# Which 24 of 32 gathered value rows TensorE adds up: rows 8 to 31 instead of three of every four

## The chip, the core and the metric

The kernel runs on one core of a Trainium2 chip. Such a core has TensorE (PE, matrix products), VectorE (DVE), ScalarE (ACT) and GpSimd (POOL), which work side by side on a shared on-chip memory, and SyncE (SP), which here only starts DMA transfers. The metric is the time of one execution on the device, in microseconds (us).

## The reference

Two transformer blocks run one after the other on 256 tokens of width 1024, each two layers deep. The change is in the second block's last part, a layer of very many small "experts", of which each token uses 128:

```python
def expert_block(args):
    tb, eb, gb = args
    act = jax.nn.gelu(jnp.einsum('td,ted->te', tb, expert_u[eb]).astype(jnp.float32), approximate=False)
    return jnp.einsum('te,ted->td', (gb * act).astype(tb.dtype), expert_v[eb])
```

For every token `tb`, the 128 numbers in `eb` name rows of two tables of 16384 x 1024 float32 numbers for each layer. With each row of `expert_u` the token forms a dot product. GELU of that, times a gate, is the weight with which the row of `expert_v` of the same number goes into the sum that is added to the token. The 128 numbers come from a search: 8 heads with two score lists of 128 each, the best 16 of each list, then the best 16 of their 256 sums, and a softmax over those as gates.

## The kernel before

A gather works on 128 tokens at once, one token in each partition: gather k brings the k-th chosen row of every token, 128 rows of 4 KB. A layer has 2 token tiles of 128 choices, and two tables, so 512 gathers. They are cut into 8 stages, four for each tile. A stage is 32 gathers of `expert_u` (the "key part" here) and then the 32 gathers of `expert_v` with the same choices (the "value part"). `g` numbers all 512 of a layer. In this text u0 to u31 and v0 to v31 are the gathers of a stage.

What each engine does in a stage:

- POOL issues the gathers in the order of `g` (L594). Each goes into one of 24 slots, taken in turn (`slot_of`). The last value part of a layer uses 16 slots only (`LENT_UNTIL`), because the other 8 lie where the next layer's weights go. Before every fourth gather POOL waits until the old contents of the next four slots were used. It waits for a count of rows that DVE has used (`free_v`) and for a count of rows that PE has used (`free_p`). Before a stage's first gather it waits for that stage's choices (`picked`).
- DVE forms a dot product for each key row (L2029). When all 32 are there and ACT has applied GELU, one product (L2051) gives the 32 weights. The moment it is done is called W here. Then DVE adds its own share of the value rows, each by one instruction (L2059) that multiplies the row by its weight and adds it to `acc`. Between these instructions stands the search for the next stage's choices, in six pieces: one piece behind each of DVE's first six value rows (`next(parts, None)`). The last stage has no search.
- ACT makes, for each value row that PE is to take, a 128x128 diagonal matrix of the weights (L1469). There is room for 12 of them.
- PE multiplies this diagonal by the row (L1144), in two halves of 512 columns that add up in PSUM over all four stages of a tile. Its rows come in the order of `g`, and for each it waits until the row has landed and until the diagonal is there. After a tile's last row it adds `acc` (L1150).

Then DVE copies the sum out (L2016), and the next layer or the final norm follows.

`by_pe` says which gathers PE takes. The other engines' programs follow from it: the list of ACT's diagonals, DVE's `continue`, and both counts on which POOL waits.

```python
by_pe = [g // SPAN % 2 == 1 and g % 4 != 3 for g in range(TOTAL)]
...
if r % BATCH == 0 and row_before(g) is not None:
    last = max(row_before(h) for h in range(g, g + BATCH))
    if freed_v[last] > seen_v:
        seen_v = freed_v[last]
        pool.wait_ge(S["free_v"], me.at(seen_v, "free_v"))
```

`SPAN` is 32 and `BATCH` is 4. So DVE has v3, v7, v11 to v31, and PE has the others.

Of the kernel before, what the change touches and what calls it, by code (L numbers as in the profile page):

```python
# [103 lines left out]
def build(nc, A, out):  # L104

    ctx = ExitStack()
    with ctx:
# [178 lines left out]
        NSTAGE, SPAN = len(STAGES), PICKS // 4  # L286
        TOTAL, NP = 2 * LAT * PICKS, 12
# [2 lines left out]
        slot_of = [g % ROWS if g < LENT_UNTIL else (g - LENT_UNTIL) % SLOTS_OWN for g in range(TOTAL)]  # L290
        uses_of = [slot_of.count(s) for s in range(ROWS)]
        nth_use = [slot_of[:g + 1].count(slot_of[g]) for g in range(TOTAL)]
        by_pe = [g // SPAN % 2 == 1 and g % 4 != 3 for g in range(TOTAL)]
        freed_p = [sum(by_pe[:g + 1]) for g in range(TOTAL)]
        freed_v = [g + 1 - freed_p[g] for g in range(TOTAL)]

# [1810 lines left out]
```

## Time and profile before

| what | value |
|---|---|
| time, median of 3 runs | 3093.94 us (3081.36 to 3099.21) |
| the profiled execution, its own time | 3089.59 us |
| its span, first to last instruction | 3087.8 us |
| TensorE's granted clock, mean | 0.869 of full speed |
| PE matmul busy | 2284.6 us, 74% |
| DVE busy | 1959.3 us, 63% |
| POOL busy | 1079.8 us, 35% |
| moved by POOL's DMA queue | 543.74 MB, of it 1024 gathers of 0.52 MB |

The busy shares are means over parts with different limits. In the expert part the gathers run from 1399.03 to 2071.2 us in the first layer and from 2375.54 to 3060.2 us in the second; there PE is busy about half of the time and the DMA engines all of it. A time of a row below is counted from the start of the span.

### The profile page before, as it was taken

What the parts mean: (1) busy time and instruction counts of PE and PEld (TensorE: products, weight loads), DVE (VectorE), ACT (ScalarE), POOL (GpSimd) and SP (SyncE); (2) the same over time, 40 slices, a digit from 0 to 9 for tenths busy, and PEclk for the clock granted to TensorE, in tenths of its full rate; (3) what the DMA queues carried; (4) which work ended last, traced back from release to release, by engine and by line L of the source; (5) the groups of instructions that cost most, each with busy time, mean ns of one, the idle gap of its engine ahead of it and who ended that gap; (6) DMA issues with size and microseconds to landing.
All of it is one profiled execution on the core that took longest, in us unless ns stands there. A gap on an engine that the chain in (4) does not pass through costs nothing.

```text
span 3087.8 us, 31968 instructions
## 1 busy us (share of the span) xinstructions
PE 2284.6 (74%) x10871; PEld 1561.8 (51%) x10871; DVE 1959.3 (63%) x3942; ACT 792.2 (26%) x1449; POOL 1079.8 (35%) x1105
## 2 busy tenths in 40 slices
PE   6999799998979989984555655558988444455555
PEld 3555678986559978873222222227888121122222
DVE  2342656765437756467787777756557787777774
ACT  1141333432323335432101111115443111101111
POOL 2000000100000000006777777760001777777774
PEclk9999899998979999997777877779999677777777
DMA  8342577562314533337999999994334999999997
GB/s 247 108 171 77 189 278 269 195 208 97 116 55 164 191 129 110 110 137 286 408 406 407 403 406 406 401 376 168 130 115 137 350 407 367 401 408 405 400 403 306
DMA packets 263393, 798.60 MB, mean 259 GB/s; under 512 B 20809, under 2 KB 23065, under 8 KB 263232
## 3 DMA queue, kind: packets, MB, share of 16 engines
q0 software_dynamic: 151552, 543.74, 45.8%
q1 hardware_dynamic: 110736, 250.62, 22.8%
q10 hardware_dynamic: 944, 2.21, 0.2%
q8 instruction: 88, 1.44, 0.2%
q14 instruction: 73, 0.60, 0.1%
HBM read 794.64 MB, written 1.84 MB: 258 GB/s over the span
## 4 chain that ended last, share of the span: by engine, by line
PE 59%; POOL 15%; DVE 9%; issue 7%; DMA 5%; ACT 3%; DVEq 1%; ACTq 0%; POOLq 0%
PE bank L1144 15%; POOL big L594 10%; PE bank L651 9%; PE bank L879 8%; PE bank L896 8%; PE bank L943 7%; POOL ring L594 5%; PE bank L962 3%; DVE ring L2029 2%; DVE xn L2029 2%; DMA big<-in_expert_u,picks 1%; PE bank L671 1%; PE bank L792 1%; DMA ring<-in_w_ff 1%; DVEq L1480 1%
## 5 line engine op out<-in xcount | busy, mean ns | idle before, releaser
L1144 PE MATMUL bank<-big,hT 128*128 128x512 f32 x1104 | 505.5, 619 | 477.7 <-ACT hT L1469 477.7
L1144 PEld LDWEIGHTS bank<-big,hT 128*128 128x128 f32 x1104 | 218.9, 200 | 762.0 <-issue 761.7
L594 POOL DMA_INDIRECT big<-in_expert_u,picks x336 | 346.6, 1032 | 671.7 <-DVE picks L2009 563.7
L594 POOL DMA_INDIRECT big<-in_expert_v,picks x368 | 365.0, 992 | 112.2 <-issue 106.7
L1750 DVE TENSOR_TENSOR w_lo<-ring,w_hi 128x1024 fp32r<-128x1024 f32 x192 | 233.3, 1222 | 148.2 <-ACT w_hi L1314 147.0
L1144 PE MATMUL bank<-ring,hT 128*128 128x512 f32 x432 | 197.5, 615 | 160.7 <-ACT hT L1469 160.7
L1314 ACT ACTIVATE w_hi<-ring 128x1024 fp32r<-128x1024 f32 x192 | 201.4, 1059 | 323.1 <-PE bank L879 133.1
L651 PE MATMUL bank<-ring,hT 128*128 128x512 f32 (+1 forms) x608 | 237.9, 552 | 7.9 <-DVE hT L1564 4.5
L2059 DVE SCALAR_TENSOR_TENSOR xn<-big,dots,xn 128x1024 f32<-128x1024 f32 x92 | 118.4, 1287 | 191.0 <-DMA big<-in_expert_v,picks 190.6
L879 PE MATMUL bank<-h_hi,w_hi 128*128 128x256 f32 x768 | 221.1, 288 | 15.5 <-DVE w_lo L1750 15.5
L2029 DVE CUSTOM_DVE_ANT_0 xn<-big,gate 128x1024 f32<-128x1024 f32 x168 | 206.0, 1226 | 39.2 <-DMA big<-in_expert_u,picks 20.5
L1144 PEld LDWEIGHTS bank<-ring,hT 128*128 128x128 f32 x432 | 85.1, 198 | 270.8 <-issue 270.8
L879 PE MATMUL bank<-h_lo,w_hi 128*128 128x256 f32 x768 | 219.3, 286 | 0.0
L879 PE MATMUL bank<-h_hi,w_lo 128*128 128x256 f32 x768 | 219.2, 285 | 0.0
L2029 DVE CUSTOM_DVE_ANT_0 ring<-big,gate 128x1024 f32<-128x1024 f32 x168 | 205.7, 1224 | 13.6 <-DMA big<-in_expert_u,picks 13.0
L1790 DVE TENSOR_TENSOR w_lo<-ring,w_hi 128x1024 fp32r<-128x1024 f32 x104 | 126.3, 1224 | 132.1 <-ACT w_hi L1336 132.1
L1469 ACT ACTIVATE hT<-eye,dots 128x128 f32<-128x128 f32 x384 | 134.9, 394 | 267.8 <-PE bank L1144 249.7
L594 POOL DMA_INDIRECT ring<-in_expert_u,picks x176 | 179.2, 1018 | 54.3 <-issue 51.5
L1460 ACT ACTIVATE dots<-dots 128x32 f32<-128x32 f32 x16 | 3.7, 229 | 755.2 <-DVEq L1480 755.2
L651 PEld LDWEIGHTS bank<-ring,hT 128*128 128x128 f32 x608 | 115.7, 192 | 123.9 <-issue 111.9
L879 PEld LDWEIGHTS bank<-h_hi,w_hi 128*128 128x128 f32 x768 | 149.4, 195 | 27.5 <-issue 23.6
L594 POOL DMA_INDIRECT ring<-in_expert_v,picks x144 | 145.6, 1011 | 43.9 <-issue 42.7
(297 smaller groups left out, 4891.7 us busy)
## 6 DMA issues: line engine op xcount, KB each, us to landing
ring<-in_w_ff SPq DMA_DIRECT2D x48, 2048.0 KB, 8.4
ring<-in_w_in SPq DMA_DIRECT2D x26, 2048.0 KB, 7.9
ring<-in_w_mod SPq DMA_DIRECT2D x24, 2048.0 KB, 12.1
ring<-in_w_query SPq DMA_DIRECT2D x8, 2048.0 KB, 8.0
ring<-in_w_out SPq DMA_DIRECT2D x6, 2048.0 KB, 8.0
big<-in_expert_v,picks POOLq DMA_INDIRECT x368, 6.6
big<-in_expert_u,picks POOLq DMA_INDIRECT x336, 6.5
ring<-in_w_diff_o SPq DMA_DIRECT2D x2, 2048.0 KB, 8.4
```

The costliest lines, as they stand in the source:

```text
L594: pool.indirect_dma_start(out=expert[slot_of[g]], out_offset=None, in_=tables[value], in_offset=bass.IndirectOffsetOnAxis(ap=picks[:, t, k ...
L651: last = nc.tensor.matmul(o, lhs[k], rhs[k], start=k == 0, stop=k == n - 1)
L879: last = nc.tensor.matmul(o[:, 0:SEQ], w, h, start=n == 0, stop=n == len(pairs) - 1)
L896: last = nc.tensor.matmul(o[:, :], h[a], w[b], start=c == i == n == 0, stop=c == 7 and i == 3 and n == 2)
L943: last = nc.tensor.matmul(o[:, 0:SEQ], w[:, at], h[:, k, :], start=n == 0, stop=n == 3 * KD - 1)
L1144: last = nc.tensor.matmul(outs[half][:, :], diag[:, (freed_p[g] - 1) % NP, :], expert[slot_of[g]][:, half * CH:(half + 1) * CH], start=Fal ...
L1314: nc.scalar.activation(shaped(w_hi[:, m % 4, :], kind), quarter(ring[:, chunk % SLOTS, :], kind, i), ACT.Copy).then_inc(hi_ready, 1)
L1469: nc.scalar.activation(diag[:, (n - 1) % NP, :], eye[:, :], ACT.Copy, scale=dots[:, t, c * SPAN + r:c * SPAN + r + 1]).then_inc(S["diag_re ...
L1750: v.tensor_tensor(shaped(w_lo[:, i, :], kind), quarter(ring[:, slot, :], kind, i), shaped(w_hi[:, i, :], kind), ALU.subtract).then_inc(lo_ ...
L1790: v.tensor_tensor(as_split(lo, kind), raw_of(m), as_split(hi, kind), ALU.subtract).then_inc(S["lo2"], 1)
L2029: v.tensor_tensor_reduce(out=junk[r % 2], in0=expert[slot_of[g]], in1=ttok[:, t, :], scale=1.0, scalar=0.0, op0=ALU.mult, op1=ALU.add, acc ...
L2059: v.scalar_tensor_tensor(acc, expert[slot_of[g]], dots[:, t, c * SPAN + r:c * SPAN + r + 1], acc, ALU.mult, ALU.add).then_inc(S["free_v"], 1)
```

## The change

It alters which value rows of a stage are DVE's and which PE's. The counts stay 8 and 24.

```diff
@@ -290,7 +290,7 @@
-        by_pe = [g // SPAN % 2 == 1 and g % 4 != 3 for g in range(TOTAL)]
+        by_pe = [g // SPAN % 2 == 1 and g % SPAN >= SPAN // 4 for g in range(TOTAL)]
         freed_p = [sum(by_pe[:g + 1]) for g in range(TOTAL)]
         freed_v = [g + 1 - freed_p[g] for g in range(TOTAL)]
```

DVE now has v0 to v7 and PE v8 to v31. The rows below show how the instructions stand, with the semaphores that each waits for.

PE at the start of a layer's last value part. `row_in0` is raised when the row in slot 0 has landed, and in this part v0 lies in slot 0, v8 in slot 8. Of before:

```order
L1144 MATMUL bank2<-big,hT 128x512 [waits diag_ready,row_in0]
L1144 MATMUL bank3<-big,hT 128x512
L1144 MATMUL bank2<-big,hT 128x512 [waits diag_ready,row_in1]
...
L1144 MATMUL bank2<-big,hT 128x512 [waits diag_ready,row_in2]
...
L1144 MATMUL bank2<-big,hT 128x512 [waits diag_ready,row_in4]
...
L1144 MATMUL bank2<-big,hT 128x512 [waits diag_ready,row_in5]
```

The same place now:

```order
L1144 MATMUL bank2<-big,hT 128x512 [waits diag_ready,row_in8]
L1144 MATMUL bank3<-big,hT 128x512
L1144 MATMUL bank2<-big,hT 128x512 [waits diag_ready,row_in9]
...
L1144 MATMUL bank2<-big,hT 128x512 [waits diag_ready,row_in10]
...
L1144 MATMUL bank2<-big,hT 128x512 [waits diag_ready,row_in11]
...
L1144 MATMUL bank2<-big,hT 128x512 [waits diag_ready,row_in12]
```

PE's first row of the part was v0 and is v8. The 24 rows behind one another are as many as before, and L1150 still follows the last.

DVE in the value part of the second stage (v0 lies in slot 0 there too), with the first two pieces of the search (L1954 to L1976):

```order
 L2051 TENSOR_TENSOR dots<-dots,gates 128x32 [waits acted]
-L2059 SCALAR_TENSOR_TENSOR xn<-big,dots,xn 128x1024 [waits row_in3]
+L2059 SCALAR_TENSOR_TENSOR xn<-big,dots,xn 128x1024 [waits row_in0]
 L1954 MAX ring<-ring 128x8 [waits emptied_sc]
...
-L2059 SCALAR_TENSOR_TENSOR xn<-big,dots,xn 128x1024 [waits row_in7]
+L2059 SCALAR_TENSOR_TENSOR xn<-big,dots,xn 128x1024 [waits row_in1]
 L1962 MAX ring<-ring 128x8 x4
 L1965 MAX_INDEX ring<-ring 128x8 x4
```

No instruction of DVE has another place. Each L2059 waits for an earlier gather, the second for v1 where it was v7.

POOL at the end of a stage that is not the last, and the beginning of the next one (the gathers v24 to v27, v28 to v31, u0 to u3). Of before:

```order
L594 DMA big<-in_expert_v,picks 128x1024 [waits free_v,free_p]
L594 DMA big<-in_expert_v,picks 128x1024 x3
L594 DMA big<-in_expert_v,picks 128x1024 [waits free_v,free_p]
L594 DMA big<-in_expert_v,picks 128x1024 x3
L594 DMA ring<-in_expert_u,picks 128x1024 [waits picked,free_v,free_p]
```

And now:

```order
L594 DMA big<-in_expert_v,picks 128x1024 [waits free_v]
L594 DMA big<-in_expert_v,picks 128x1024 x3
L594 DMA big<-in_expert_v,picks 128x1024 [waits free_v]
L594 DMA big<-in_expert_v,picks 128x1024 x3
L594 DMA ring<-in_expert_u,picks 128x1024 [waits picked,free_p]
```

These slots were last v0 to v3, v4 to v7 and v8 to v11. A group of four now waits for one engine, where it waited for both.

## Rows read from the trace of the kernel before

**Rows 1.** windows: one whole stage; us, then busy us by engine, clock, DMA share, GB/s.

```profile
1580.00:1663.00 83.00, 44.35 (x99) 19.29 (x98) 64.68 (x142) 11.46 (x28) 63.65 (x64) 0.75 1.02 404
```

**Rows 2.** waits of the whole span: who <- whom, us in total, times, longest.

```profile
POOL big L594 <- DVE picks L2009: 565.9, 11, 281.2
POOL big L594 <- issue: 204.3, 670, 0.3
```

**Rows 3.** timeline of POOL over a stage: start, us, what, idle before it.

```profile
1573.76 0.94 POOL L594 DMA_INDIRECT big<-in_expert_u,picks  x1 [0.31 <-issue]
...
1615.22 1.01 POOL L594 DMA_INDIRECT ring<-in_expert_v,picks  x1 [0.31 <-issue]
...
1650.65 0.94 POOL L594 DMA_INDIRECT ring<-in_expert_v,picks  x1 [0.30 <-issue]
...
1656.99 0.94 POOL L594 DMA_INDIRECT big<-in_expert_u,picks  x1 [0.31 <-issue]
```

**Rows 4.** line 594, the gathers: ns min/median/max, first and last start.

```profile
L594 POOL DMA_INDIRECT big<-in_expert_v,picks x368: 937/940/1985, 1449.7 to 3059.3; - x184
```

**Rows 5.** timeline of DVE in that stage's value part.

```profile
1622.69 0.19 DVE L2051 TENSOR_TENSOR dots<-dots,gates 128x32 f32<-128x32 f32 x1
...
1657.29 1.28 DVE L2059 SCALAR_TENSOR_TENSOR xn<-ring,dots,xn 128x1024 f32<-128x1024 f32 x1 [1.76 <-DMA ring<-in_expert_v,picks]
```

**Rows 6.** waits of DVE from 1622.9 to 1657.4.

```profile
DVE xn L2059 <- DMA ring<-in_expert_v,picks: 5.0, 3, 2.7
DVE xn L2059 <- DMA big<-in_expert_v,picks: 4.7, 4, 2.2
```

**Rows 7.** timeline, the value part with the least room: DVE, then POOL's 28th gather.

```profile
2778.46 0.13 DVE L2051 TENSOR_TENSOR dots<-dots,gates 128x32 f32<-128x32 f32 x1
...
2804.22 0.94 POOL L594 DMA_INDIRECT big<-in_expert_v,picks  x1 [0.30 <-issue]
```

**Rows 8.** timeline, last value part of the first layer: POOL, then DVE.

```profile
2040.09 0.94 POOL L594 DMA_INDIRECT big<-in_expert_v,picks  x1 [0.31 <-issue]
...
2043.97 0.94 POOL L594 DMA_INDIRECT big<-in_expert_v,picks  x1 [0.30 <-issue]
...
2051.39 1.28 DVE L2059 SCALAR_TENSOR_TENSOR xn<-big,dots,xn 128x1024 f32<-128x1024 f32 x1 [3.84 <-DMA big<-in_expert_v,picks]
```

**Rows 9.** chain of waits (start, us, what) across the end of the first layer.

```profile
2038.20 44.46 PE bank L1144 x96
...
2097.64 23.27 PE bank L943 x192
```

**Rows 10.** timeline beside it: ACT and DVE at the next layer's weights.

```profile
2088.99 1.06 ACT L1336 ACTIVATE w_hi<-ring 128x1024 fp32r<-128x1024 f32 x1 [26.50 <-DMA ring<-in_w_in]
...
2093.79 1.22 DVE L1790 TENSOR_TENSOR w_lo<-ring,w_hi 128x1024 fp32r<-128x1024 f32 x1
```

**Rows 11.** timeline, last value part of the second layer: POOL, then DVE.

```profile
3028.50 0.94 POOL L594 DMA_INDIRECT big<-in_expert_v,picks  x1 [0.30 <-issue]
3029.74 0.94 POOL L594 DMA_INDIRECT big<-in_expert_v,picks  x1 [0.30 <-issue]
...
3055.38 0.94 POOL L594 DMA_INDIRECT big<-in_expert_v,picks  x1 [0.30 <-issue]
...
3035.14 1.29 DVE L2059 SCALAR_TENSOR_TENSOR xn<-big,dots,xn 128x1024 f32<-128x1024 f32 x1 [3.86 <-DMA big<-in_expert_v,picks]
...
3065.75 1.28 DVE L2059 SCALAR_TENSOR_TENSOR xn<-big,dots,xn 128x1024 f32<-128x1024 f32 x1 [3.73 <-DMA big<-in_expert_v,picks]
```

**Rows 12.** chain of waits at the end of the program.

```profile
3027.86 42.86 PE bank L1144 x96
3070.72 1.73 PE bank L1150 x4
```

**Rows 13.** windows of PE from the start of both last value parts.

```profile
2038.20:2044.80 6.60, 6.60 (x9) 0.54 1.03 408
3027.86:3031.20 3.34, 3.34 (x5) 0.57 1.03 407
```

## The prediction, made before the changed kernel ran

> **What bounds the kernel now.** I read the windows first. In a whole stage of the expert part [rows 1] the DMA engines' share is 1.02 at 404 GB/s, while PE is busy 44.35 of 83 us and DVE 64.68. So no compute engine fills a stage. Then the waits: who stops POOL? The large total behind `picks` (565.9 us) is two waits of 281 us, one for each layer, in which the first choices don't exist yet. That leaves under 4 us for the other 9 times, and 670 times the idle time before a gather is 0.3 us with no releaser [rows 2]. So POOL practically never waits for a slot or for a search. The timeline of POOL says the same: from u0 to the next stage's u0 it takes 1656.99 - 1573.76 = 83.2 us [rows 3], which is 64 gathers at 1.30 us, one call of 0.94 us and 0.3 us after another, some of them longer (up to 1.9 us) [rows 4]. Within a stage the gathers set the pace, and it doesn't matter which engine adds up which row, so long as each slot is free in time.
>
> At two places this is not so: the end of each layer. There the chain of waits leaves POOL and goes over DVE's last dot products to PE: 44.46 us in the first layer [rows 9], 42.86 us in the second [rows 12], 24 value rows in one unbroken run. PE starts just after W, because v0 has landed by then. The last row, v31, lands at 3065.75 [rows 11], PE ends its 24 rows at 3070.72 [rows 12]. So PE is the last at the end of a layer, by a run that starts with its first row and never starves: 42.86 / 24 = 1.79 us for a row, against a landing every 1.28 us (v7 to v28 are 21 gathers in 3055.38 - 3028.50 = 26.88 us [rows 11]).
>
> **The change part by part.** Nothing is added or removed: 8 rows on DVE at 1.28 us and 24 on PE at 1.79 us, as before. Three things move.
>
> *PE's first row is v8, not v0.* In the 14 parts that aren't a layer's last this moves PE by about 8.5 us, and there is room for it. PE would end near W + 8.5 + 44.5 = W + 53. Its last slots (v28 to v31) are wanted by u20 of the next stage, 24 gathers after v28, and v28 is called about 28.7 us after W (1650.65 + 0.94 - 1622.88; [rows 3, 5]), so at W + 28.7 + 24 x 1.28 = W + 59. Room 6 us, cost nothing. ACT makes its last diagonals later too, and the gates of the next stage behind them, but those are wanted a whole stage later.
>
> In the two last parts it is on the path. v8 can't be used before it has landed.
> - First layer: v8 is called at 2040.09. v11 is called at 2043.97 and DVE, which waits for it, starts on it at 2051.39 [rows 8], so a gather takes 7.42 us here and v8 lands at 2047.51. PE started at 2038.20 [rows 9]. Shift 9.3 us.
> - Second layer: v7 is called at 3028.50 and lands at 3035.14, 6.64 us. v8 is called at 3029.74 [rows 11] and lands at 3036.38. PE started at 3027.86 [rows 12]. Shift 8.5 us.
>
> From there PE has the same 24 rows. It doesn't starve, as 1.79 us is more than 1.28. Its slots don't bind either: v28 needs v12 to v15, and PE, 8 rows on, has used v15 by 3036.38 + 8 x 1.79, some 2 us more for the slow start, 3052.7; POOL comes to v28 at 3055.38 [rows 11]. So the end moves by the whole shift. The slow start: TensorE's granted clock is about half (0.54 for 6.6 us, 0.57 for 3.3 us [rows 13]), that is near the 1.2 GHz level after its rest, and then 2.4 GHz. Rows in that time take about double, so it costs 3.3 and 1.7 us, which is the difference of 44.46 and 42.86. PE rests longer now but was already at the lower level, so I leave both as they are. Bounds: the first tail could draw the short one (-1.6 us), the second the long one (+1.6).
>
> Does the first layer's shift reach the end? The next layer's weights land at 2088.99 (ACT starts on them then), DVE's first split of them stands at 2093.79 [rows 10], and the first product starts at 2097.64 [rows 9]. The weights are ready first; what is waited for is x, which comes by way of PE's sum. So yes, all 9.3.
>
> *DVE's rows come early, with the search between them.* DVE adds v0 to v7 from W on. W is 1622.69 + 0.19 = 1622.88, and before it started its seventh row at 1657.29, 34.4 us later [rows 5], of which it waited 5.0 + 4.7 = 9.7 us for landings [rows 6]. The six rows and the whole search are thus 24.7 us of work. All of v0 to v7 land ahead of their turn now, so I take the waits as gone. With two more rows v7 is used at W + 24.7 + 2.6 = W + 27.3. The search ends some 7 us sooner, which POOL doesn't need.
>
> *POOL's wait ahead of v28.* The slots of v28 to v31 held v4 to v7, all DVE's. Before, v7 was DVE's second row. Now it is the eighth, used at W + 27.3. What is queued behind this wait is every later gather. POOL gets there when v27 is called: W + 28.7 in the stage shown [rows 3, 5], room 1.4 us. The least room of the 14 parts: W is 2778.46 + 0.13 and v27 is called by 2804.22 + 0.94 [rows 7], that is W + 26.6, 0.7 us too early. One other has 26.8, and all the rest 27.5 or more. If both are paid in full that is 1.2 us; if the DMA engines have enough queued, nothing. I take 1.0, near the full price.
>
> A rule bears on that choice. The trace has a gather every 1.30 us with the DMA engines' share at 1.02 [rows 1, 3], which reads as DMA engines that are full, with work queued. The Trainium skill (DMA: Bandwidth & Descriptors, Anatomy of one DMA — SWDGE (gpsimd) path) fits such a transfer as about 2.0 us fixed plus the bytes over 436 GB/s. An estimate by that page is 1.20 us of moving for 0.52 MB, less than POOL's 1.28, so POOL's calls and not the DMA engines would be the bound and every stall of POOL would be paid in full, 1.2 us. By the trace's share it would be nearer 0. The sum hardly changes.
>
> Sum: 9.3 + 8.5 + 1.0 = 18.8 us. On the profiled execution's own 3089.59 that gives 3108.4. Its time is 4.3 us under the median of the runs shown, so on the median it is 3093.94 + 18.8 = 3112.7, about 3113 us, 0.6% slower. The likeliest case's own range is 3106 to 3119: the clock's 1.6 to either side, the stall's 0 to 3, and some 2 to 3 for how a median falls.
>
> **The rivals.**
> - *POOL stalls in every stage.* If a row of DVE right behind a piece of search costs more than I read (some 0.3 us at each of seven joints, 2 us), v7 is used at W + 29.3, against a typical W + 28.3. That is 1 us in each of 14 parts, 14 us more: 3127. For it: the room is small, 1.4 us where I looked. Against it: the waits taken away are read from rows, and DVE shows no other gap.
> - *The first tail is hidden.* If the weights of the second layer were what the first product waits for, 9.3 us would go: 3103. Against it: they are there 8.6 us before the product starts.
> - *Not slower.* This one is a single mechanism in POOL's calls. At 1.28 us 64 gathers are 81.9 us, but a stage takes 83.2 [rows 3]; the difference is in a long call or two [rows 4]. If these come from DVE's search, whose late pieces now run earlier and where POOL's calls are less disturbed, up to 14 x 1.3 = 18 us comes back and the result is 3095. It decides from about 4 us on, where the result is within what can be measured. For it: the excess is there in every stage. Against it: the work of DVE is only moved, and long calls stand in key parts too, where there is no search.
> - *The share doesn't matter in the tail*, because v31 on DVE was the last thing: no. DVE ended it at 3065.75 + 1.28, PE 3.7 us later [rows 11, 12].
>
> **How the numbers follow.** The forecast has 0.62, stalls in every stage 0.12, the hidden first tail 0.08, the not-slower case 0.10, and 0.08 is for something I don't see, to both sides. About 0.5% (15.5 us, up to 3109.4) is what a measurement of this kernel can tell from no change, and the forecast lies only 3 us beyond that, so of its 0.62 I give 0.15 to "same". Slower: 0.47 + 0.12 + 0.05 = 0.64. Same: 0.15 + 0.08 + 0.08 + 0.02 = 0.33. Faster: 0.03, from what is left of the not-slower case and the unseen. The range from 3097 to 3126 leaves out most of the not-slower case and half of the stalls.
>
> **What would show it.** In the trace of the changed kernel: PE's first row in each last value part starts some 9 us after the weights (L2051) and not 0.6, and its run of 24 rows is again 43 to 44.5 us, so v31 is long there when PE takes it. DVE's eight rows there end about 11 us after W. In other parts DVE's eighth row ends near W + 27.3, and u0 to u0 stays 83.2 us. A gap of POOL ahead of v28 of 1 us or more in most stages would be the first rival; a stage of 82 us the third. If both tails' shift is there and the time isn't up by 15 to 22 us, something gave it back in the stages, and I was wrong that the gathers can't go faster.

## The result: 1.1% slower, about 19 us of it in the two tails

The changed kernel takes 3119.54 us (median of 4 runs, 3118.92 to 3131.09). The kernel before, run again beside it, takes 3090.08 us. The ratio is 1.0106, with a 95% interval from 1.0077 to 1.0135: between 24 and 42 us more. (Here and below the ratio is an estimate over the single runs with its interval, and not the quotient of the two medians, which is 1.0095 here. Executions that fell into the chip's slow state are left out of ratios.) The two profiled executions are 29.7 us apart in their spans (3117.5 against 3087.8). 3113 us was forecast.

### The profile after

The windows of a whole stage, which answer to [rows 1] (busy us of PE, its weight loads, DVE, ACT and POOL, then the granted clock, DMA share and GB/s), of the changed kernel:

```profile
1581.00:1664.00 83.00, 42.55 (x94) 18.43 (x93) 65.05 (x141) 9.97 (x27) 63.94 (x63) 0.75 1.01 394
```

DVE, PE and POOL are about as busy as before. The gathers bring 394 GB/s, where it was 404. The waits of the changed kernel, to set beside [rows 2]:

```profile
POOL big L594 <- DVE picks L2009: 564.0, 2, 283.4
POOL big L594 <- issue: 208.0, 682, 0.3
PE bank L1144 <- DMA big<-in_expert_v,picks: 399.0, 10, 41.9
```

POOL waits for `picks` twice only, once in each layer. Apart from 3.6 and 4.0 us ahead of each layer's u8, where it waited 2.9 and 3.8 before, it waits for no slot, and there is no gap ahead of v28. PE's idle time between two value parts, some 40 us, now ends with a landing (v8's) in all 16. POOL's timeline over the stage that answers to [rows 3], u0, v0 and the next u0, of the changed kernel:

```profile
1581.15 0.94 POOL L594 DMA_INDIRECT big<-in_expert_u,picks  x1 [0.30 <-issue]
...
1622.76 1.00 POOL L594 DMA_INDIRECT ring<-in_expert_v,picks  x1 [0.30 <-issue]
...
1665.80 0.94 POOL L594 DMA_INDIRECT big<-in_expert_u,picks  x1 [0.30 <-issue]
```

u0 to u0 is 1665.80 - 1581.15 = 84.6 us, where it was 83.2. This is the part of the result that I hadn't forecast. Since no row shows a new wait, the calls themselves must have become longer.

The ends of the two layers, of the chain of waits of the changed kernel (start, us, what), to set beside [rows 9] and [rows 12]:

```profile
2065.36 44.50 PE bank L1144 x96
```

```profile
3056.68 43.78 PE bank L1144 x96
3100.46 1.73 PE bank L1150 x4
```

And DVE around W in the last value part:

```profile
3047.33 0.19 DVE L2051 TENSOR_TENSOR dots<-dots,gates 128x32 f32<-128x32 f32 x1
3047.64 10.92 DVE L2059 SCALAR_TENSOR_TENSOR xn<-big,dots,xn 128x1024 f32<-128x1024 f32 x8
```

W is 3047.33 + 0.19 = 3047.52. DVE's eight rows follow in one run of 10.92 us. PE starts at 3056.68, which is 9.2 us after W, where it was 0.6 (3027.86 after a W of 3027.25), and then needs 43.78 us. In the first layer PE starts 10.1 us after W and needs 44.50.

### Where the 29.7 us are

Taken from the starts of u0, of W and of PE's run in each kernel's profiled execution:

| stretch | before | changed | difference |
|---|---|---|---|
| first layer, u0 of stage 0 to u0 of stage 7 | 589.5 | 607.8 | +18.3 |
| first layer, last stage's u0 to W | 49.0 | 48.3 | -0.8 |
| first layer, W to PE's start | 0.6 | 10.1 | +9.5 |
| first layer, PE's run | 44.5 | 44.5 | 0 |
| second layer, u0 of stage 0 to u0 of stage 7 | 602.3 | 596.0 | -6.3 |
| second layer, last stage's u0 to W | 49.4 | 48.8 | -0.6 |
| second layer, W to PE's start | 0.6 | 9.2 | +8.6 |
| second layer, PE's run | 42.9 | 43.8 | +0.9 |

The tails are 19.0 us. The stages are 12.0 us with a very uneven share. Most stages are alike: 11 of the 14 in each kernel (without the first of each layer and one long one) take 82.1 to 83.8 us before and 83.4 to 84.9 us now, 1.0 us more in the mean. But each of the two executions also has one long stage, and it isn't the same one: before it was the third of the second layer (89.9 us), now the seventh of the first (88.3 us). That alone moves a single execution by 4 to 7 us, and the comparison of profiles has to be made without it.

### The profile page after: what moved, and what is told of

Same layout as the page of the kernel before. It is cut to its first block, busy times and chain, and to the rows that moved or that the text cites. A ratio compares the mean times of both kernels' runs of the same rounds, so it can differ in the third digit from the quotient of the medians.

```text
span 3117.5 us, 31848 instructions
## 1 busy us (share of the span) xinstructions
PE 2284.8 (73%) x10871; PEld 1561.6 (50%) x10871; DVE 1963.3 (63%) x3942; ACT 792.5 (25%) x1449; POOL 1091.7 (35%) x1105
## 4 chain that ended last, share of the span: by engine, by line
PE 59%; POOL 19%; issue 8%; DVE 5%; DMA 5%; ACT 2%; DVEq 1%; ACTq 0%; POOLq 0%
PE bank L1144 15%; POOL big L594 13%; PE bank L651 9%; PE bank L879 8%; PE bank L896 8%; PE bank L943 7%; POOL ring L594 6%; PE bank L962 3%; DMA big<-in_expert_v,picks 2%; PE bank L671 1%; PE bank L792 1%; DMA ring<-in_w_ff 1%; DMA ring<-in_expert_v,picks 1%; DVEq L1480 1%; PE bank L800 1%
## 5 line engine op out<-in xcount | busy, mean ns | idle before, releaser
L1144 PE MATMUL bank<-big,hT 128*128 128x512 f32 x1088 | 492.9, 615 | 399.0 <-DMA big<-in_expert_v,picks 399.0
L594 POOL DMA_INDIRECT big<-in_expert_u,picks x336 | 342.9, 1021 | 672.7 <-DVE picks L2009 564.0
L594 POOL DMA_INDIRECT big<-in_expert_v,picks x368 | 377.5, 1026 | 112.2 <-issue 108.9
L1144 PE MATMUL bank<-ring,hT 128*128 128x512 f32 x448 | 208.5, 626 | 268.8 <-DMA ring<-in_expert_v,picks 268.8
L2029 DVE CUSTOM_DVE_ANT_0 xn<-big,gate 128x1024 f32<-128x1024 f32 x168 | 205.9, 1226 | 144.2 <-DMA big<-in_expert_u,picks 125.7
L2029 DVE CUSTOM_DVE_ANT_0 ring<-big,gate 128x1024 f32<-128x1024 f32 x168 | 205.9, 1225 | 11.2 <-DMA big<-in_expert_u,picks 10.4
L2029 DVE CUSTOM_DVE_ANT_0 xn<-ring,gate 128x1024 f32<-128x1024 f32 x88 | 107.9, 1226 | 100.4 <-DMA ring<-in_expert_u,picks 90.5
```

What stands on the lines that cost most here:

```text
L594: pool.indirect_dma_start(out=expert[slot_of[g]], out_offset=None, in_=tables[value], in_offset=bass.IndirectOffsetOnAxis(ap=picks[:, t, k ...
L1144: last = nc.tensor.matmul(outs[half][:, :], diag[:, (freed_p[g] - 1) % NP, :], expert[slot_of[g]][:, half * CH:(half + 1) * CH], start=Fal ...
L2029: v.tensor_tensor_reduce(out=junk[r % 2], in0=expert[slot_of[g]], in1=ttok[:, t, :], scale=1.0, scalar=0.0, op0=ALU.mult, op1=ALU.add, acc ...
```

## What holds POOL's calls

I listed which calls were longer than 0.94 us. In every regular stage of the changed kernel three long ones stand at the same gathers: v10 at about 1.85 us, v13 at 1.72 and v22 at 1.39 (or all three one gather off, where W comes sooner or later). Here is one value part of the changed kernel, the DVE instructions L2059 first:

```profile
2550.08 1.28 DVE L2059 SCALAR_TENSOR_TENSOR xn<-big,dots,xn 128x1024 f32<-128x1024 f32 x1
...
2554.59 1.29 DVE L2059 SCALAR_TENSOR_TENSOR xn<-big,dots,xn 128x1024 f32<-128x1024 f32 x1
...
2566.78 1.29 DVE L2059 SCALAR_TENSOR_TENSOR xn<-big,dots,xn 128x1024 f32<-128x1024 f32 x1
```

The three POOL calls there:

```profile
2550.32 1.85 POOL L594 DMA_INDIRECT big<-in_expert_v,picks  x1 [0.30 <-issue]
...
2554.97 1.72 POOL L594 DMA_INDIRECT big<-in_expert_v,picks  x1 [0.30 <-issue]
...
2567.49 1.39 POOL L594 DMA_INDIRECT ring<-in_expert_v,picks  x1 [0.31 <-issue]
```

The first call ends at 2550.32 + 1.85 = 2552.17, which is 0.81 us after L2059 ended (2550.08 + 1.28 = 2551.36). The second ends at 2556.69 and its L2059 at 2555.87: 0.82. The third ends at 2568.88, its L2059 at 2568.07: 0.81. A normal call is 0.94 us. So these calls were held until L2059 was over, and needed 0.81 us more from there. The traces of the two kernels and of the first three runs below have 539 calls that begin between 0.12 and 1.14 us after an L2059 has begun, and every one of them ends 0.81 to 0.83 us after it. The 53 that begin within its first 0.09 us last 0.94 us, as if L2059 weren't there. The other way round nothing shows: L2059 takes 1.28 us also where a call was under way when it began. The kernel before has the same rule in its rows. L2059 in the stage of [rows 3]:

```profile
1647.00 1.28 DVE L2059 SCALAR_TENSOR_TENSOR xn<-big,dots,xn 128x1024 f32<-128x1024 f32 x1 [0.82 <-DMA big<-in_expert_v,picks]
...
1652.10 1.28 DVE L2059 SCALAR_TENSOR_TENSOR xn<-big,dots,xn 128x1024 f32<-128x1024 f32 x1 [2.24 <-DMA big<-in_expert_v,picks]
```

and POOL's calls:

```profile
1647.29 1.81 POOL L594 DMA_INDIRECT ring<-in_expert_v,picks  x1 [0.30 <-issue]
...
1651.89 0.94 POOL L594 DMA_INDIRECT ring<-in_expert_v,picks  x1 [0.30 <-issue]
1653.14 1.06 POOL L594 DMA_INDIRECT ring<-in_expert_v,picks  x1 [0.30 <-issue]
```

1647.29 + 1.81 = 1649.10 is 0.82 us after L2059's end at 1648.28. The call at 1651.89 had 0.21 us before L2059 started and isn't touched. The call after it, at 1653.14, had 0.24 us of L2059 left and lasts 1.06 us. So before the change one L2059 usually cost POOL 0.12 us: it started when its row landed, and landings keep step with POOL's calls. After the change the landing no longer sets its start. It comes in a series that starts at W, with a piece of search between two rows, and in that series it is under way when the calls of v10, v13 and v22 begin.

Added over all 1024 calls, the time above 0.94 us is 75 us before and 87 us now, 12 us more. The stages were 12.0 us longer in the table.

The Trainium skill (SBUF — State Buffer, SBUF: two separate sides) states this as a lock: DVE and GpSimd share a pair of ports, which is taken for a whole instruction by a DVE operation with two SBUF inputs, against a GpSimd operation that reads SBUF. The row and `acc` are two SBUF inputs, and a gather reads its row numbers from SBUF. The trace agrees in that a held call ends 0.81 us after L2059's end, wherever in it the call began after the first 0.1 us. The prediction's sum has no term for it, since DVE's work was the same before and after. What changed was its place in time relative to the calls.

The dot products of the key part (L2029) have two SBUF inputs too. From the long stage of the kernel before:

```profile
2569.22 1.23 DVE L2029 CUSTOM_DVE_ANT_0 ring<-big,gate 128x1024 f32<-128x1024 f32 x1 [0.25 <-DMA big<-in_expert_u,picks]
```

```profile
2570.08 1.18 POOL L594 DMA_INDIRECT ring<-in_expert_u,picks  x1 [0.30 <-issue]
```

2570.08 + 1.18 = 2571.26, 0.81 us after 2570.45. In the key part of a regular stage this costs 0.5 to 2.3 us, and in that of a long one 5.0 and 5.7. Some of the search's instructions hold calls as well, but little: 3.0 us in all in the value parts of each kernel.

**The theory**, then: 19 us of the result are PE's late start in the tails, the rest is that DVE's instructions with two SBUF inputs hold more of POOL's calls. The rivals: the longer stages are chance; they come from POOL waiting for slots; they come from the search's instructions; the calls aren't the bound, and what they lose is made up by the DMA queue.

## The experiments

All comparisons are with the kernel before, run beside them on the same chip. Its own runs spread by 1% or so, so a ratio's interval is 0.25 to 0.4% to either side, and the profiles have to tell the smaller things apart. A profile is a single execution, so its own long stages have to be kept out of the comparison. The words "gather span" stand for the time from a layer's first gather call to its last: 671.2 and 683.7 us in the kernel before, 688.2 and 676.8 in the changed one.

### The tails alone (e1_tail_only)

```diff
-by_pe = [g // SPAN % 2 == 1 and g % 4 != 3 for g in range(TOTAL)]
+by_pe = [g // SPAN % 2 == 1 and (g % SPAN >= SPAN // 4 if g >= TOTAL - SPAN else g % 4 != 3) for g in range(TOTAL)]
```

> The new split (v0 to v7 on DVE) only in each layer's last value part, the old one (every fourth) in the other 14. Tail theory: PE starts at v8's landing, 9.2 to 9.5 us after W, so both tails end 9.5 us later: 19 us more than before, and a stage stays at about 83 us from u0 to u0. Rival (all of the 29.7 us between the two profiled spans sits in the tails' consequences): 30 us more. Rival (the tails are hidden in part): under 10 us.

Measured: 3108.63 us, ratio 1.0093 (1.0062 to 1.0124), 19 to 38 us more. In its profile PE starts 9.1 and 9.2 us after W in the two tails. The gather spans add up to 1355.4 us, where they were 1354.9, and the time of POOL's calls above 0.94 us adds up to 74 us, where it was 75. Ten regular stages take 82.1 to 84.1 us and there are no long calls at v10, v13 and v22; but it has a stage of 85.8 and one of 88.9 us. So the tails cost at least the 19 us of the theory, and the time alone doesn't exclude even the rival's 30. The profile puts the cost at the tails and not at the stages.

### The other 14 parts alone (e2_stages_only)

The same line with the two rules exchanged.

> The new split in the 14 value parts that are not a layer's last, the old one in the two last. Hold theory (a gather that POOL calls while DVE's L2059 runs is held until that instruction ends, and lasts 0.81 us more from there): three calls of each value part, those of v10, v13 and v22, last 1.85, 1.72 and 1.39 us as in the changed kernel, a stage takes about 84 us instead of 83, 14 us more than before in all (10 to 18), ratio about 1.005. Rival (the longer stages of the profiled execution were chance, and only the tails count): no difference from before, ratio 1.000. Rival (POOL waits for slots ahead of v28): gaps of POOL over 0.35 us ahead of v28.

Measured: 3102.43 us, ratio 1.0057 (1.0023 to 1.0092), 7 to 28 us more. The calls over 1.2 us in one value part of this kernel, from POOL's timeline:

```profile
2539.82 1.86 POOL L594 DMA_INDIRECT big<-in_expert_v,picks  x1 [0.31 <-issue]
2544.47 1.72 POOL L594 DMA_INDIRECT big<-in_expert_v,picks  x1 [0.31 <-issue]
2556.99 1.38 POOL L594 DMA_INDIRECT ring<-in_expert_v,picks  x1 [0.31 <-issue]
```

They are those of v10, v13 and v22, and three such calls are there in all 14 parts (in some one gather off). The time above 0.94 us is 85 us in all, near the changed kernel's 87. Regular stages take 83.5 to 85.1 us. No gap of POOL is over 0.35 us except those ahead of a layer's u0 and u8, which all the kernels have. Chance and slots are out. Both halves of the change cost something, and 0.93% and 0.57% are more together than the 1.06% of the change, but within the intervals.

### DVE's rows first, then the whole search (e3_rows_first)

```diff
                         flush()
-                        next(parts, None)
                     for _ in parts:
                         pass
```

> The new split everywhere, but DVE adds its eight rows one behind the other and does the whole search for the next stage after them. PE and the slots are as in the changed kernel, so the tails cost 19 us. Hold theory: the calls fall in step with L2059 as in the last value part of the changed kernel, eight calls of 1.07 us, 1.0 us of holds for a part instead of 2.5: a stage 1.4 us shorter than in the changed kernel, 14 x 1.4 = 20 us under it, about 10 us over before. Rival (the long calls come from the search's instructions): the long calls stay, only at other gathers, and the time is that of the changed kernel, 30 us over before. Rival (chance): 19 us over before.

Measured: 3108.48 us, ratio 1.0072 (1.0036 to 1.0109). DVE's run of eight rows in this kernel:

```profile
2545.40 10.92 DVE L2059 SCALAR_TENSOR_TENSOR xn<-big,dots,xn 128x1024 f32<-128x1024 f32 x8
```

and some of POOL's calls beside it:

```profile
2546.54 0.95 POOL L594 DMA_INDIRECT big<-in_expert_v,picks  x1 [0.31 <-issue]
2547.80 1.07 POOL L594 DMA_INDIRECT big<-in_expert_v,picks  x1 [0.30 <-issue]
2549.17 1.07 POOL L594 DMA_INDIRECT big<-in_expert_v,picks  x1 [0.30 <-issue]
```

The calls at v10, v13 and v22 are normal. In their place six to eight calls beside the run last 1.07 us each: with 0.3 us between them they fall into L2059's own step of 1.37 us. Ten regular stages take 82.4 to 83.7 us, 1.1 us less in the mean than in the changed kernel, and there are a stage of 85.9 and one of 86.9. The search's instructions stand closer together here than ever, and the three long calls are gone, so they weren't the cause of those. They do hold calls, one of about 1.2 us behind v23 among them, 8.6 us in all against 3.0 in the changed kernel. The time doesn't bear the theory out: by the ratio it is 22 us over before (11 to 34), above the forecast 10. The interval holds chance's 19 and the other rival's 30. What settles this point is the trace.

### DVE's sum in PSUM, new split (e4_psum_after)

```diff
-    v.memset(acc, 0.0)
+    v.memset(pair[:, :], 0.0)
...
-    v.scalar_tensor_tensor(acc, expert[slot_of[g]], dots[:, t, c * SPAN + r:c * SPAN + r + 1], acc,
+    v.scalar_tensor_tensor(pair[:, :], expert[slot_of[g]], dots[:, t, c * SPAN + r:c * SPAN + r + 1], pair[:, :],
...
     if c == 3:
         flush()
+        v.tensor_copy(acc, pair[:, :])
+        flush()
```

`pair` is the PSUM of banks 4 and 5, which nothing else uses there.

> The new split everywhere, with DVE's sum kept in PSUM: L2059 reads one operand from SBUF (the row) and one from PSUM, and writes PSUM. A copy to SBUF stands at the end of each tile, where DVE is idle. Hold theory, if the hold needs both operands in SBUF: no call of the value parts is long beside L2059, 2.5 us less for a stage than in the changed kernel (35 us in all), so about 5 us under before, with the tails' 19 us still in it. Rival (any long DVE instruction holds POOL): as the changed kernel, 30 us over before. Rival (chance): 19 us over before.

Measured: 3108.36 us, ratio 1.0106 (1.0066 to 1.0145). The expected 35 us under the changed kernel didn't come: its ratio is the same 1.0106. The time alone is that of the rival, by which any long DVE instruction holds POOL. The trace decides against that rival. The instruction itself, with its least, median and longest duration in ns:

```profile
L2065 DVE SCALAR_TENSOR_TENSOR pair<-big,dots,pair x96: 1287/1289/1291, 1459.0 to 3043.3; 128x1024 f32<-128x1024 f32 x96
```

It takes the same 1.29 us, and of the 128 of them not one holds a call: in no value part does a long call end 0.81 us after it, though 80 calls begin well inside one. So the hold is gone when the sum is in PSUM. Here an operand and the output were moved together; the run on the key part below moves the operand alone. What came in its place, from POOL's timeline (v27 and v28 of one part):

```profile
2556.32 0.94 POOL L597 DMA_INDIRECT big<-in_expert_v,picks  x1 [0.30 <-issue]
2558.90 0.94 POOL L597 DMA_INDIRECT big<-in_expert_v,picks  x1 [1.64 <-DVE pair L2065]
```

POOL, no longer held, comes to v28 sooner, and now it does wait for v7's slot: it is idle for 1.1 or 1.6 us (0.3 us of it is usual) in 12 of 14 parts, 14 us of waiting in all. This is the wait that the prediction spoke of. Nine stages take 82.3 to 83.1 us, 1.3 us less in the mean than a regular one of the changed kernel (three others take 84.6 to 87.6), and the profiled execution's span is 13.5 us below it. Why the median of the runs shows nothing of that stays open.

### The same with the old split (e5_psum_before)

> The old split (every fourth row), with DVE's sum kept in PSUM. Hold theory, hold only for an instruction with two operands in SBUF: the holds of POOL's calls beside L2059, 1.7 us for a stage in the trace of before, are gone, 14 x 1.7 = 24 us less than before, ratio 0.992. Rival (the DMA engines and not POOL's calls are the bound, so that calls which get shorter bring nothing): no difference from before, a stage of 83 us.

Measured: 3083.93 us, ratio 0.9984 (0.9958 to 1.0011). No gain that can be told, where 24 us were forecast. The time that POOL's calls of the value parts last above 0.94 us fell from 29.9 to 11.2 us over both layers, and the gather spans became 672.7 and 670.8 us. The stages still take 81.9 to 83.7 us. Of the 18.7 us less of holds 12 came back as waits: POOL is now idle ahead of each stage's u0, 14.7 us in all above the usual 0.3, where it was 2.7. It isn't the rival as it was written, but it is close to it: something near 82 us a stage is there behind the held calls.

### The key part's operand in PSUM (e6_key_psum)

```diff
-v.tensor_tensor_reduce(out=junk[r % 2], in0=expert[slot_of[g]], in1=ttok[:, t, :], scale=1.0,
+v.tensor_tensor_reduce(out=junk[r % 2], in0=expert[slot_of[g]], in1=tok[:, :], scale=1.0,
```

with `tok` in banks 6 and 7, filled from `ttok` once for each tile.

> The old split, with the token tile that L2029 multiplies each key row by copied to PSUM, so that L2029 reads one operand from SBUF. Hold theory: calls of the key part (0.96 to 1.0 us each second one, and 1.3 to 2.0 us in the one stage in eight or so that takes 86 to 90 us) fall to 0.94. That is 1.1 us for a regular stage and 5 to 10 us for each of the one to three long ones and the two first ones: 30 us less than before (20 to 45). Rival (the long calls of key parts come from the DMA engines' queue, not from DVE): no difference, and the long stages stay.

Measured: 3075.43 us, ratio 0.9957 (0.9932 to 0.9982), 13 us less (6 to 21), where 30 (20 to 45) were forecast. And its runs lie close together: ten within 8.3 us, where 30 of the kernel before beside them lie within 40. The four kernels below that have the same change don't repeat this (their runs lie within 18 to 35 us), so it isn't shown as an effect of it. In the profile there is no stage of 85 us or more but the first of each layer. The excess of the key parts' calls fell from 44.7 to 12.9 us. One group of calls of line 594 in the kernel before (ns, least, median, longest):

```profile
L594 POOL DMA_INDIRECT ring<-in_expert_u,picks x176: 936/962/1836, 1426.3 to 3018.3; - x176
```

and the same calls in this one:

```profile
L596 POOL DMA_INDIRECT ring<-in_expert_u,picks x176: 936/937/1645, 1425.8 to 3000.7; - x176
```

Here L2029's counterpart still writes SBUF, and of 337 calls that begin well inside one none is held. So it is the second input in SBUF that matters, not the output. And the long stages that come and go are held calls in the key part: in those of the two kernels 21 and 18 of the 32 calls are over 0.97 us, and the next stage is regular again. Stages of 86 us or more, each layer's first left out, stand in five of the seven profiles with both of L2029's inputs in SBUF and in none of the five with one in PSUM.

### Both operands in PSUM (e7_both_psum)

> The old split, both changes of the two runs before it. Hold theory: every call 0.94 us, a stage 64 x 1.245 = 79.7 us if the DMA engines carry 421 GB/s, and every stage alike: 14 x 3.2 = 45 us less than before, some 15 us more in the first and long stages, 3030 us (3015 to 3050). Rival (the DMA engines are the next bound at about 411 GB/s, the rate at which the last value parts are served): a stage of 81.6 us, 3050 us. Rival (POOL's calls aren't the bound): 3085 us.

Measured: 3076.10 us, ratio 0.9960 (0.9929 to 0.9991): 12 us less (3 to 22), no more than the run before it, and far from the forecast 3030. Outside each layer's first stage there is not one long call in a key part, but a stage still takes 82.1 to 83.8 us. Here is where it goes, v31 and the next u0 of a stage in this kernel:

```profile
1643.46 0.94 POOL L597 DMA_INDIRECT ring<-in_expert_v,picks  x1 [0.30 <-issue]
1648.34 0.94 POOL L597 DMA_INDIRECT big<-in_expert_u,picks  x1 [3.94 <-DVE picks L2012]
```

POOL is idle for 3.94 us, 0.3 of it as always, and waits for the next choices. It does so at each stage's end, for 1.5 to 4.1 us. The search's last piece stands behind v23's landing, and a gather now takes 8.7 us to land in the median. The calls come faster than the DMA engines work, so the queue grows until POOL waits for what stands behind it. The time of all calls above 0.94 us is 7 us here, and what POOL waits within the layers is 42.

### Twelve rows for DVE in the tails (e8_both_tail12)

```diff
-by_pe = [g // SPAN % 2 == 1 and g % 4 != 3 for g in range(TOTAL)]
+by_pe = [g // SPAN % 2 == 1 and (g % 8 not in (2, 5, 7) if g >= TOTAL - SPAN else g % 4 != 3) for g in range(TOTAL)]
```

> As the run before it, and in each layer's last value part DVE takes 12 rows (the third, sixth and eighth of every eight) and PE 20. Tail theory: PE's run ends with v31's landing and no longer by its own length, 3.3 us sooner at each layer's end, 7 us less than the run before. Rival (the end of a layer is set by v31's landing anyway): no difference from the run before.

Measured: 3071.67 us, ratio 0.9940 (0.9909 to 0.9971). From the call of v31 to the start of PE's last products (L1150's counterpart) it is 12.8 and 12.6 us at the two tails, and it was 15.5 and 15.9 us in the run before: 6 us less in both together, 7 forecast. The medians differ by 4 us, which the intervals don't tell apart. In the profile a shorter run of PE does end a tail sooner.

### The two combined (e9_best_rows_first and e10_best_between)

Both have both operands in PSUM, the 12-row tails and the new split in the other 14 parts; the first also has the rows ahead of the search.

> Both operands in PSUM, DVE has v0 to v7 in the 14 parts that aren't a layer's last and adds them before the search, and 12 rows of every eight's third, sixth and eighth in the two last parts. In the run of both operands in PSUM alone POOL's calls are all 0.94 us but it waits 1.5 to 4.1 us for the next choices at each stage's end, since the search there ends behind v23's landing. Here the search ends about 28 us after W whatever lands, and v7's slot is free 11 us after W. Theory that POOL's calls are then the bound: 64 x 1.245 = 79.7 us for a stage, 14 x 3 = 42 us less than the run of both operands with 12 tail rows, 3030 us. Rival (the DMA engines are the bound at 400 to 411 GB/s, as their share of 1.02 says): a stage of 81.6 to 83 us with calls that get long from the queue, 0 to 14 us less than that run, 3058 to 3072 us.

> As the run beside it, but with the search's pieces between DVE's rows, as in the changed kernel. v7 is used 27.7 us after W, POOL comes to v28 26.8 us after W if its calls are 0.94 us, so there is a gap of 1.0 to 1.6 us ahead of v28 as in the run of the changed kernel with DVE's sum in PSUM. Theory that POOL's calls are the bound: 80.8 us for a stage, 15 us more than the run beside it. Rival (the DMA engines are the bound): no difference from the run beside it.

Measured: 3070.07 us, ratio 0.9936 (0.9912 to 0.9961), and 3080.19 us, ratio 0.9971 (0.9950 to 0.9992). In the first, the search is no longer behind a landing, and calls are held only by pieces of the search, by less than 5 us in all. POOL still waits up to 4 us ahead of most stages, for the next choices or for a row that PE has yet to use: it is that far ahead of the landings. A gather's time to landing in the kernel before was

```profile
DMA to landing us min/median/max: 4.2/6.5/8.9
```

and in this one

```profile
DMA to landing us min/median/max: 4.1/12.3/15.7
```

with a stage's window of

```profile
1580.00:1663.00 83.00, 43.35 (x95) 18.87 (x94) 64.35 (x142) 11.46 (x28) 62.26 (x67) 0.75 1.03 409
```

The stages are irregular (79.9 to 84.5 us), but the gather spans are 664.2 and 664.8 us: one gather every 1.30 us, 0.52 MB / 1.30 us = 404 GB/s in the mean, 409 at full flow (in eleven of the twelve windows of a stage between the first and the last), with POOL far ahead. That is the DMA engines' pace, and nothing that POOL does better brings more. The theory that the calls are the bound fell. In the second kernel (its profile is of its slowest execution, 3099.98 us) POOL is idle for 1.6 to 6.6 us ahead of v28 for the same slots as in e4, and its gather spans are 669.4 and 669.5 us: more than the rival said and less than the theory. Nearly all of the difference to the first lies in each layer's first stage, 93 us against 88.

So the kernel before is at 671 and 684 us against a floor of 664 of its gathers. It is close enough to the floor that taking the holds away brought less than they lasted (e5 to e7), and far enough that 1 us more for each stage shows.

## Why the prediction was right, and where it wasn't

- *PE's start in the tails*: forecast 9.3 and 8.5 us, measured 9.5 and 8.6. The way it was worked out (v8's call plus the time that its neighbours took to land) held to 0.2 us.
- *PE's run*: forecast unchanged, with a draw of up to 1.6 us for the slow start. It was 44.50 and 43.78 against 44.46 and 42.86, so 0.9 us of the possible 1.6.
- *The first tail reaches the end*: from PE's L1150 to the second layer's first gather call 293.05 us before and 293.06 now. Nothing was hidden.
- *DVE's eighth row at W + 27.3*: it is W + 27.7 in most parts. The rows' waits did go away, and no joint cost 0.3 us.
- *The wait ahead of v28, 1.0 us*: it was 0, because POOL's held calls brought it to v28 later, mostly 29.8 us after W in place of some 28.3. As soon as the holds were removed (e4) it came, not in two parts but in 12, and 14 us in all. That is nearly the first rival, which had been given 0.12. DVE's side of this wait was judged rightly, POOL's wasn't.
- *"Nothing is added or removed. Three things move", and "u0 to u0 stays 83.2 us"*: this step failed. A regular stage takes 1.0 us more, 12 us over the stages of the profiled pair, for a term that stood in the sum as nothing: the time for which DVE's rows hold POOL's calls, about 1.7 us in a stage before and 2.5 now. The sum of 18.8 was short by 11 us in the profiled pair and by 14 in the ratio. The time of 3119.5 is inside the range and just outside the likeliest case's own. That it is inside is partly luck: the upper end of 3126 made room for stalls ahead of v28, which didn't happen, and that room took in a mechanism that isn't in the prediction. The rival "not slower" named the right thing, POOL's long calls and DVE's place beside them, with the sign reversed: it said that they might get fewer. The argument that I held against it ("the work of DVE is only moved") was the mistake, since it is the position of that work beside a call that sets the price.
- *Two small readings*: the nine other waits for choices are 4.2 us (565.9 less 281.2 and 280.5) and not under 4, and the longest call in [rows 4] is 1.985 us and not 1.9. The sum uses neither.
- *What bounds a stage*: I kept two readings open, POOL's calls or the DMA engines. By an estimate from the Trainium skill's rate (DMA: Bandwidth & Descriptors, Anatomy of one DMA — SWDGE (gpsimd) path), 436 GB/s, the DMA engines would have room at 1.20 us for a gather. The measurement differs and decides: with nearly all holds gone the gathers come at 1.30 us on average, and in the windows at no more than about 410 GB/s.

## What to carry to other kernels

When work is dealt out between engines, ask which engine gets the *first* piece of the last round: an engine that was the last to finish and now starts later moves the end by all of it, however balanced the shares are. Moving work in time isn't free where two engines share something: look whether the other engine's instructions got longer, not only whether new gaps came. Comparing the end of each long call with the end of the other engine's last instruction gave the holder away here: the difference was the same each time. And before shortening one engine's issue, measure what the next bound is; here the variants went after 24 to 60 us, and the gathers' own pace left about 20.

## What the runs showed of the hardware

- A GpSimd gather call that begins while DVE runs an instruction with two inputs in SBUF ends 0.81 us after that instruction (539 of 539 that began 0.12 to 1.14 us into L2059; none of the 53 that began in its first 0.09 us was held), so a call of 0.94 us lasts up to 1.99 us. With one of the two inputs in PSUM it lasts 0.94 us, with the output in SBUF or not. DVE's instruction takes the same time either way (1.285 and 1.289 us).
- The loss depends on the phase: the same eight DVE instructions cost POOL about 1.7 us in a stage when they start with landings, 2.5 us in the changed kernel's series, and 1.0 us back to back.
- Moving the key part's operand to PSUM took away the stages of 86 to 90 us (five profiles without one). One of the kernels that have it also had its ten runs within 8 us, the others didn't.
- With calls hardly held and POOL ahead, the gathers of 128 rows of 4 KB came at 409 GB/s in a stage's window and one every 1.30 us over a layer.
- Not settled: what makes a key part now and then fall into the bad phase and not the others; why the runs' times of e3 and e4 don't follow their shorter stages; and why e1 and e2 together lie above the whole change. The last is within the intervals.
